# Rope tables folded with the norm weights on GpSimd, rope read from PSUM, and a new order within the tiles

### What is the reference?

```python
q = apply_rope(rms_norm(q.reshape(B, S, N_Q_HEADS, HEAD_DIM), q_norm[l]), cos, sin)   # 8 heads of 64
k = apply_rope(rms_norm(k.reshape(B, S, N_KV_HEADS, HEAD_DIM), k_norm[l]), cos, sin)  # 2 heads of 64
y_b = swa_attention(q, k, v, sinks[l]) @ w_proj_b[l]
...
# spatial_gating
vg = rms_norm(jax.nn.gelu(v).reshape(B, S, SGU_GROUPS, SGU_GROUP_DIM), v_norm)
s = jnp.einsum('gts,bnsgc->bntgc', w_causal, vc) + b_s.T[None, None, :, :, None]
return u * s.reshape(B, S, SGU_WIDTH)
...
# apply_rope(t): t1, t2 = halves of a head
return jnp.concatenate([t1 * cos - t2 * sin, t2 * cos + t1 * sin], axis=-1)
```

### What was edited?

GpSimd forms, per block, the cosine and the sine table times the norm weights of q and of k (`tab`, two buffers). The two rope multiplies read q and k from PSUM and multiply by these tables, so `scale_qk` goes; each is split in q (8 heads) and k (2 heads). The norm weight of the SGU values moves from a multiplication of the values to the addition of the bias, as its per-partition scalar. The release of the PSUM banks follows the new readers. In the orders of TensorE, ScalarE and VectorE some steps of a tile change places or are merged. Core of the diff:

```diff
@@ Mem
-        self.qkg, o = at("qkg", AB, [128, 640], F32)
+        self.tab, o = at("tab", AB, [128, 2, 2, 128], F32)
+        o = AB + 2560
@@ tensor_program, tm: release of the banks
-            W, w, out = (..., (m.Wq, 512, (m.v_tm, 12 * J + 4)), (m.Wkv, ..., (m.v_tm, 12 * J + 5)))[n]
+            W, w, out = (..., (m.Wq, 512, (m.v_tm, 12 * J + 5)), (m.Wkv, ..., (m.v_tm, 12 * J + 7)))[n]
@@ tensor_program, order of a tile (extract)
             gate(l, tau, 0, 2)
+            gate(l, tau, 1, 0)
+            branch(l, tau, 0, 1)
             if nxt:
                 u(l, tau + 1)
-            gate(l, tau, 1, 0)
-            branch(l, tau, 0, 1)
             branch(l, tau, 0, 2)
...
             gate(l, tau, 4, 0)
+            branch(l, tau, 4, 0)
             gate(l, tau, 4, 1)
-            branch(l, tau, 4, 0)
             gate(l, tau, 4, 2)
             branch(l, tau, 4, 1)
-            branch(l, tau, 4, 2)
             gate(l, tau, 5, 0)
             gate(l, tau, 5, 1)
             if len(nxt) > 2:
                 tr(l, nxt[2])
+            branch(l, tau, 4, 2)
...
+            if len(nxt) > 1:
+                fin(l, nxt[1])
             gate(l, tau, 6, 1)
-            if len(nxt) > 1:
-                fin(l, nxt[1])
...
+            wout(l, tau, 7)
             if nxt:
                 wp(l, tau + 1)
-            wout(l, tau, 7)
@@ scalar_program, order of a tile (extract)
-            if nxt:
-                u(l, tau + 1)
             gate(l, tau, 1, 0)
             if len(nxt) > 0:
                 tr(l, nxt[0])
+            if nxt:
+                u(l, tau + 1)
...
             if tau + 2 <= NMT:
-                squares(n_mix(l, tau + 2), 0, 2)
-                squares(n_mix(l, tau + 2), 2, 4)
+                squares(n_mix(l, tau + 2), 0, 4)
@@ vector_program
+    def table(J, k, q, heads):
+        return m.tab[:, J % 2, k, 64 * q:64 * q + 64].rearrange("p (h b) -> p h b", h=2).unsqueeze(1).broadcast_to([128, heads, 2, 32])
-    def scale_qk(l, o):
-        J = J0[l] + o
-        v.tensor_tensor(out=b4(m.qkg[:, 0:512], 8), in0=b4(ps[:, m.b_tm[J][1], :], 8),
-                        in1=m.rows[:, l, 0:64].unsqueeze(1).broadcast_to([128, 8, 64]), op=ALU.mult).then_inc(m.v_tm, 1)
-        v.wait_ge(m.a_tm, 6 * J + 6)
-        v.tensor_tensor(out=b4(m.qkg[:, 512:640], 2), in0=b4(ps[:, m.b_tm[J][2], 0:128], 2),
-                        in1=m.rows[:, l, 64:128].unsqueeze(1).broadcast_to([128, 2, 64]), op=ALU.mult).then_inc(m.v_tm, 1)
-    def rope_mul(l, o):
-        J, k = J0[l] + o, job_block(l, o) + 3
-        H, A, B = (x[:].rearrange("p (a h b) -> p a h b", a=10, h=2) for x in (m.qkg, m.ro, m.sqr))
-        v.wait_ge(m.v_tm, 12 * J + 5)
-        v.tensor_tensor(out=A, in0=H, in1=m.cosT[:, k, :].unsqueeze(1).unsqueeze(1).broadcast_to([128, 10, 2, 32]), op=ALU.mult).then_inc(m.v_tm, 1)
-        v.tensor_tensor(out=B, in0=H[:, :, ::-1, :], in1=m.sinT[:, k, :].unsqueeze(1).unsqueeze(1).broadcast_to([128, 10, 2, 32]),
-                        op=ALU.mult).then_inc(m.v_tm, 1)
+    def rope_mul(l, o):
+        J = J0[l] + o
+        v.wait_ge(m.p_tab, 2 * J + 2)
+        for q, c0, c1, heads in ((0, 0, 512, 8), (1, 512, 640, 2)):
+            H, A, B = (x.rearrange("p (a h b) -> p a h b", a=heads, h=2)
+                       for x in (ps[:, m.b_tm[J][1 + q], 0:c1 - c0], m.ro[:, c0:c1], m.sqr[:, c0:c1]))
+            if q:
+                v.wait_ge(m.a_tm, 6 * J + 6)
+            v.tensor_tensor(out=A, in0=H, in1=table(J, 0, q, heads), op=ALU.mult).then_inc(m.v_tm, 1)
+            v.tensor_tensor(out=B, in0=H[:, :, ::-1, :], in1=table(J, 1, q, heads), op=ALU.mult).then_inc(m.v_tm, 1)
@@ rope_add
-        v.tensor_tensor(out=b4(m.gl[:, 256:512], 4), in0=b4(m.gl[:, 0:256], 4), in1=m.rows[:, l, 128:192].unsqueeze(1).broadcast_to([128, 4, 64]),
-                        op=ALU.mult).then_inc(m.v_tm, 1)
@@ fin
-        v.tensor_tensor(out=m.sgt[:, :, 0:w], in0=b4(ps[:, m.b_fin[Q][1], 0:256], 2)[:, :, 128 - w:128], in1=m.brep[:, l, :, 128 - w:128],
-                        op=ALU.add).then_inc(m.v_fin, 1)
+        v.scalar_tensor_tensor(out=m.sgt[:, :, 0:w], in0=b4(ps[:, m.b_fin[Q][1], 0:256], 2)[:, :, 128 - w:128], scalar=m.vecs[:, l, NV - 1:NV],
+                               in1=m.brep[:, l, :, 128 - w:128], op0=ALU.mult, op1=ALU.add).then_inc(m.v_fin, 1)
@@ vector_program, order of a tile (extract)
             gated(l, tau, 4, 1)
             add1(l, tau, 4)
-            if len(nxt) > 2:
-                normed_v(l, nxt[2])
...
             if len(nxt) > 2:
                 mask(l, nxt[2], 0)
+                normed_v(l, nxt[2])
@@ gpsimd_program
+    def tables(l, o):
+        J, tau, k = J0[l] + o, tile_of(l, o), job_block(l, o) + 3
+        if o >= 4 and o == tile_jobs(l, tau)[0]:
+            p.wait_ge(m.v_mn, 8 * n_mix(l, tau) + 8)
+        if J >= 2:
+            p.wait_ge(m.v_tm, 12 * J - 24 + 7)
+        g = m.rows[:, l, 0:128].rearrange("p (q h b) -> p q h b", q=2, h=2)
+        C, S = (m.tab[:, J % 2, i, :].rearrange("p (q h b) -> p q h b", q=2, h=2) for i in range(2))
+        p.tensor_tensor(out=C, in0=g, in1=m.cosT[:, k, :].unsqueeze(1).unsqueeze(1).broadcast_to([128, 2, 2, 32]), op=ALU.mult).then_inc(m.p_tab, 1)
+        p.tensor_tensor(out=S, in0=g[:, :, ::-1, :], in1=m.sinT[:, k, :].unsqueeze(1).unsqueeze(1).broadcast_to([128, 2, 2, 32]),
+                        op=ALU.mult).then_inc(m.p_tab, 1)
...
         for o in range(4 * l, NJOB[l]):
+            if o + 1 < NJOB[l] and (o < 3 or o + 1 != tile_jobs(l, tile_of(l, o + 1))[0]):
+                tables(l, o + 1)
             power(l, o)
+            if o >= 3 and o + 1 < NJOB[l] and o + 1 == tile_jobs(l, tile_of(l, o + 1))[0]:
+                tables(l, o + 1)
```

More of the change, by code:

```diff
@@ L25 @@
 EPS = 1e-6
-NV = 8 + 8 + 2 + 44 + 132
+NV = 8 + 8 + 2 + 44 + 132 + 1
 NR = 64 * 3 + 8
@@ L320, in __init__ @@
         self.p_pow = sem("p_pow")
+        self.p_tab = sem("p_rope_tables")
         self.b_n, self.b_tm, self.b_tr, self.b_qk, self.b_fin, self.b_u, self.b_wp = {}, {}, {}, {}, {}, {}, {}
@@ L387, in tm @@
                 continue
-            W, w, out = ((m.Wsx, 256, (m.a_tm, 6 * J + 1)), (m.Wq, 512, (m.v_tm, 12 * J + 4)),
-                         (m.Wkv, 512 if o else 256, (m.v_tm, 12 * J + 5)))[n]
+            W, w, out = ((m.Wsx, 256, (m.a_tm, 6 * J + 1)), (m.Wq, 512, (m.v_tm, 12 * J + 5)),
+                         (m.Wkv, 512 if o else 256, (m.v_tm, 12 * J + 7)))[n]
             if o <= 1:
@@ L557, in tensor_program @@
     tr(0, 0)
-    tm(0, 2, 0, 1)
+    tm(0, 2, 0, 3)
     tr(0, 1)
-    tm(0, 2, 1, 3)
     qk(0, 1, 0)
@@ L583, in tensor_program @@
             if len(nxt) > 0:
-                tm(l, nxt[0], 0, 1)
-                tm(l, nxt[0], 1, 2)
-                tm(l, nxt[0], 2, 3)
+                tm(l, nxt[0], 0, 3)
             gate(l, tau, 0, 0)
@@ L609, in tensor_program @@
             if len(nxt) > 1:
-                tm(l, nxt[1], 1, 2)
-                tm(l, nxt[1], 2, 3)
+                tm(l, nxt[1], 1, 3)
             gate(l, tau, 2, 0)
@@ L660, in tensor_program @@
             branch(l, tau, 5, 2)
-            gate(l, tau, 6, 1)
             if len(nxt) > 1:
                 fin(l, nxt[1])
+            gate(l, tau, 6, 1)
             if len(nxt) > 2:
@@ L892, in scalar_program @@
     tm_v(0, 1)
+    tm(0, 2)
     tr(0, 0)
-    tm(0, 2)
     tr(0, 1)
@@ L911, in scalar_program @@
     exp(0, 3, 1)
+    squares(n_mix(0, 1), 4, 8)
     fin(0, 2)
-    squares(n_mix(0, 1), 4, 8)
     rsqrt(n_mix(0, 1))
@@ L946, in scalar_program @@
             gate(l, tau, 2, 0)
-            gate(l, tau, 2, 1)
             if len(nxt) > 1:
                 tm_v(l, nxt[1])
+            gate(l, tau, 2, 1)
             gate(l, tau, 2, 2)
@@ L991, in scalar_program @@
             if tau + 2 <= NMT:
-                squares(n_mix(l, tau + 2), 4, 6)
-                squares(n_mix(l, tau + 2), 6, 8)
+                squares(n_mix(l, tau + 2), 4, 8)
                 rsqrt(n_mix(l, tau + 2))
@@ L1104, in norm_first @@
                                    op0=ALU.mult, op1=ALU.mult).then_inc(m.v_mn, 1)
+    def table(J, k, q, heads):
+        return m.tab[:, J % 2, k, 64 * q:64 * q + 64].rearrange("p (h b) -> p h b", h=2).unsqueeze(1).broadcast_to([128, heads, 2, 32])
     def first_keys(l):
-        J, k = J0[l], job_block(l, 0) + 3
-        H, A, B = (x[:, 512:640].rearrange("p (a h b) -> p a h b", a=2, h=2) for x in (m.qkg, m.ro, m.sqr))
+        J = J0[l]
+        H, A, B = (x.rearrange("p (a h b) -> p a h b", a=2, h=2) for x in (ps[:, m.b_tm[J][1], 0:128], m.ro[:, 512:640], m.sqr[:, 512:640]))
         v.wait_ge(m.a_tm, 6 * J + 3)
@@ L1114, in first_keys @@
         v.wait_ge(m.a_tm, 6 * J + 6)
-        v.tensor_tensor(out=b4(m.qkg[:, 512:640], 2), in0=b4(ps[:, m.b_tm[J][1], 0:128], 2),
-                        in1=m.rows[:, l, 64:128].unsqueeze(1).broadcast_to([128, 2, 64]), op=ALU.mult).then_inc(m.v_tm, 2)
-        v.wait_ge(m.v_tm, 12 * J + 5)
```

(41 more changed lines are left out.)

### What does the profiler show before the change?

How to read it: one execution, slowest core, us unless ns; L and a number is a source line. 1 busy time by engine, 2 the same in 40 slices (tenths; PEclk the granted TensorE clock), 3 DMA queues, 4 the chain that set the end, 5 groups by cost and what they waited for, 6 DMA issues and landing times.

```text
span 1996.9 us, 38202 instructions; the slowest of 8 cores (1993.5 to 1996.9 us)
## 1 busy us (share of the span) xinstructions
PE 1884.7 (94%) x11829; PEld 1068.0 (53%) x11829; DVE 1387.7 (69%) x2657; ACT 990.1 (50%) x1827; POOL 168.1 (8%) x154
## 2 busy tenths in 40 slices
PE   4689999999999999999997899999999999999999
PEld 1355555555555555555544565555557555555555
DVE  4576776766496949495974767667656968677684
ACT  3555555644273626262644555555533645445452
POOL 3111010112110000000111110101121100000000
PEclk8799999999999999999998999999999999999999
DMA  9932213126995030202778021130179930212102
GB/s 177 174 65 73 65 32 96 33 65 119 189 180 140 1 106 7 86 26 70 129 131 176 4 86 55 43 96 23 64 149 182 171 99 22 83 37 68 48 22 57
DMA packets 110530, 172.14 MB, mean 86 GB/s; under 512 B 11264, under 2 KB 81152, under 8 KB 110336
## 3 DMA queue, kind: packets, MB, share of 16 engines
q0 software_dynamic: 31856, 63.41, 20.5%
q1 hardware_dynamic: 77616, 105.86, 18.1%
q10 hardware_dynamic: 864, 0.43, 0.1%
HBM read 198.43 MB, written 34.64 MB: 117 GB/s over the span
## 4 chain that ended last, share of the span: by engine, by line
PE 83%; DVE 8%; issue 4%; ACT 3%; DMA 2%; DVEq 0%; SPq 0%; POOL 0%; ACTq 0%; POOLq 0%
PE ps L533 31%; PE ps L545 15%; PE ps L490 12%; PE ps L395 8%; PE ps L520 6%; PE ps L508 4%; PE ps L468 2%; PE ps L417 1%; PE ps L371 1%; DMA Wq<-wq 1%; PE ps L430 1%; DVE ro L1162 1%; ACT L787 1%; DVE th L1232 1%; DVE sqr L1163 1%
## 5 line engine op out<-in xcount | busy, mean ns | idle before, releaser
L533 PE MATMUL ps<-hF,Wup 128*128 128x451 bf16 (+3 forms) x3520 | 650.3, 343 | 0.0
L1264 DVE SCALAR_TENSOR_TENSOR acc<-ps,vecs_s,acc 128x449 f32<-128x449 f32 (+3 forms) x880 | 531.3, 651 | 47.3 <-ACT acc L861 42.7
L861 ACT ACTIVATE acc<-ps,vecs_s 128x449 f32<-128x449 f32 (+3 forms) x440 | 308.5, 703 | 452.1 <-PE ps L533 446.9
L533 PEld LDWEIGHTS ps<-hF,Wup 128*128 128x128 bf16 x3520 | 343.1, 97 | 293.7
L490 PE MATMUL ps<-hM,Wgp 128*128 128x384 bf16 (+3 forms) x2304 | 380.3, 314 | 8.8 <-ACT th L851 8.7
L545 PE MATMUL ps<-gT,Wdn 128*128 128x449 bf16 (+3 forms) x1760 | 319.9, 342 | 0.0
L490 PEld LDWEIGHTS ps<-hM,Wgp 128*128 128x128 bf16 x2304 | 220.4, 98 | 133.8 <-issue 21.0
L545 PEld LDWEIGHTS ps<-gT,Wdn 128*128 128x128 bf16 x1760 | 170.9, 97 | 144.9 <-issue 0.9
L1232 DVE SCALAR_TENSOR_TENSOR th<-th,ps 128x384 f32<-128x384 f32 (+3 forms) x288 | 149.0, 518 | 107.3 <-PE ps L508 93.4
L851 ACT ACTIVATE th<-ps 128x384 f32<-128x384 f32 (+3 forms) x288 | 130.9, 464 | 167.3 <-PE ps L490 149.5
L1282 DVE TENSOR_TENSOR xf<-ps,xf 128x449 f32<-128x449 f32 (+3 forms) x80 | 47.0, 597 | 162.9 <-PE ps L545 135.2
(11 more groups left out here) (139 smaller groups left out, 1649.1 us busy)
## 6 DMA issues: line engine op xcount, KB each, us to landing
Wup<-wup POOLq DMA_DIRECT2D x44, 512.0 KB, 28.0
Wgp<-wgp POOLq DMA_DIRECT2D x16, 1024.0 KB, 23.8
x<-xr SPq DMA_DIRECT2D x72, 192.0 KB, 2.0
Wdn<-wdn POOLq DMA_DIRECT2D x16, 704.0 KB, 21.9
xr<-xw SPq DMA_DIRECT2D x40, 192.0 KB, 5.2
xna<-x SPq DMA_DIRECT2D x40, 192.0 KB, 4.0
xr<-x SPq DMA_DIRECT2D x40, 192.0 KB, 4.5
xn<-x SPq DMA_DIRECT2D x32, 225.5 KB, 6.0
```

The source lines that it names most:

```text
L533: i = t.matmul(ps[:, b, 0:w], lhsT=m.Wup[j][:, gv, kc, :], rhs=m.hF[:, kc, 0:w], start=(kc == 0), stop=(kc == 7))
L861: a.activation(out=m.acc[:, v % 3, gv, 0:w], in_=ps[:, (2 * v + gv) % 5, 2:2 + w], func=AF.Identity, scale=m.vecs[:, l, 62 + ch * 3 + 2:62 ...
L1264: v.scalar_tensor_tensor(out=acc, in0=ps[:, (2 * q + gv) % 5, k:k + w], scalar=m.vecs[:, l, 62 + ch * 3 + k:62 + ch * 3 + k + 1], in1=acc, ...
```

### How long did it take before?

| | us |
|---|---|
| three runs | 1998.46, 1999.52, 2236.18 |
| profiled execution, its time | 1997.89 |
| its span (slowest of 8 cores) | 1996.9 |
| TensorE busy | 1884.7 (94%) |
| VectorE busy | 1387.7 (69%) |
| ScalarE busy | 990.1 (50%) |
| GpSimd busy | 168.1 (8%) |

### What happened to the run time?

The kernel now needs 0.61% less time.

| | before | after |
|---|---|---|
| time, us (median) | 1999.52 | 1988.22 |
| ratio after to before, 95% interval | | 0.9939, 0.9925 to 0.9953 |
| span of the profiled slowest core, us | 1996.9 | 1987.2 |
| spans of the eight cores, us | 1993.5 to 1996.9 | 1976.5 to 1987.2 |
| TensorE / VectorE / GpSimd busy, us | 1884.7 / 1387.7 / 168.1 | 1883.6 / 1357.4 / 210.3 |

The account below looks back on a forecast made before the run. TensorE was taken to bound the kernel nearly everywhere, so only its waits count: 10 to 12 us at the transposes plus 2 to 4 us guessed, about 14 us off 1999.5, giving 1985 us, range 1968 to 2000.

Parts of the forecast that it names:

- a sum of about 14 us: Whole kernel: shorter TensorE waits, 10 to 12 us at the transposes plus 2 to 4 us guessed, taken off 1999.5 us.
- 38 us were said to fall away: VectorE, projections to normalised queries and keys: 1.09 us less per block, 38 us over 35 blocks.
- the wait that makes this necessary: Projections and u matmuls waiting for a PSUM bank release late by about the saved 1.09 us.
- TensorE bounds the kernel, and only its waits can be won: Mixing part: TensorE busy 119.73 of 123 us; no matmul goes, so only its waits on other engines can shorten.
- Four multiplies that read PSUM cost 1.93 us per block in place of 3.02: VectorE, per block: five instructions of 3.02 us go, four multiplies reading PSUM at 684 and 282 ns replace them.
- Of the transposes' 18.4 us some 10 to 12 go: TensorE's transposes wait 21 times for normalised queries and keys, 0.88 us on average; the shorter chain removes 10 to 12 us.
- The release of the bank of the spatial mixing (SGU) and the small reorderings give 2 to 4 us, by a guess: TensorE's 7.8 us wait for the SGU bank, with small order changes, may give 2 to 4 us more.
- the way to a slower kernel: Late PSUM release delays projections and u, transposes no earlier: some 12 us lost, 2011 us; slower by over 2%: 0.03.
- GpSimd's tables may come late: Rope multiplies on VectorE also wait for GpSimd's tables, for whose products no row has a price; no size given.

### Why was the prediction right?

The forecast was 1985 us, within 2%, by a sum of about 14 us; measured were 1988.22 us, 11.3 us off the 1999.52 us before (ratio 0.9939, 0.9925 to 0.9953).

The main cause: VectorE's path from the projections to the normalised q and k became 1.1 us shorter per block, and TensorE's transposes had been waiting for its end: 18.4 us in 21 waits before, 5.2 us in 4 after. With two unread reductions of 1.1 us per block put back ahead of the normalised values, the changed kernel took 2004.29 us and the transposes waited 20.7 us; with the same work put behind them it took 1983.79 us and they waited 4.9 us. So it is the length of the path, not VectorE's load, of which 38 us were said to fall away and whose busy time fell by 29.8 us (1387.7 to 1357.9 us on core 1). Alone the shorter path gave 4 us; the rest came only together with a later place for u, the matmuls of the spatial gating's u; the prediction named the wait that makes this necessary but gave it no price in its sum. That the sum came out near is in part luck for that reason.

Point by point:

- *TensorE bounds the kernel, and only its waits can be won.* Held in the main: on core 1 its busy time is 1884.7 us before and 1886.1 us after, while the span fell from 1996.9 to 1981.7 us. But the order of the steps moves the busy time too, a term that the prediction left out: the same 1624 matmuls of three steady tiles took 234.33 us before, 234.79 us in the changed kernel and 233.40 us with the new arithmetic and only u moved.
- *Four multiplies that read PSUM cost 1.93 us per block in place of 3.02.* Held: 684 + 680 + 279 + 279 ns are 1.92 us. The Trainium skill says, in "VectorE: DVE Perf Modes", in the section on the perf-mode tier table, that a `tensor_tensor` in fp32 runs at the same basic rate from SBUF and from PSUM. The trace agrees: from SBUF, 640 columns took 820 ns and 256 took 419 ns, 401 ns for 384 columns; from PSUM, 512 took 684 ns and 128 took 279 ns, 405 ns for 384 columns.
- *Of the transposes' 18.4 us some 10 to 12 go.* They lost 13.2 us (18.4 to 5.2), the longest wait fell from 3.2 to 1.6 us.
- *The release of the bank of the spatial mixing (SGU) and the small reorderings give 2 to 4 us, by a guess.* Mis-sized, and not a sum of its own. The wait for that bank fell from 7.8 to 2.3 us, though the addition that frees it, now with a multiplication in it, grew from 407 to 466 ns on core 1. But with the new order and the old arithmetic this wait fell to 1.6 us as well and the kernel took 2001.69 us (ratio 1.0011, 1.0001 to 1.0021): alone it brings nothing.
- *q and k hold their PSUM banks longer, and u or the projections may pay for it.* This was given as the way to a slower kernel, with the transposes no earlier. Half of it is real: the wait came, but the transposes were earlier all the same. With the new arithmetic in the old order u waited 9.2 us, 0.71 us in a steady tile, for the rope multiplies to release its bank, and the kernel took 1995.54 us: only 4 us of gain were left, though the transposes' wait had fallen to 5.4 us. Moving u alone behind one more gate and branch took that wait to 1.3 us and the time to 1983.91 us (ratio 0.9927, 0.9910 to 0.9943). The prediction took the move of u for one of the small reorderings; it is the one that keeps the gain. The Trainium skill, in "Perfetto Trace Analysis", section "Optimization Strategy", says that the same gap repeating on the engine that should be saturated can mean that there is not enough PSUM for the next tile; the trace agrees, with a gap in 11 tiles whose releaser is the last reader of the bank that u takes, and it went by taking the bank later, not by more PSUM.
- *GpSimd's tables may come late.* They did not: none of the rope multiplies shows idle time before it, and a pair of products takes 633 + 578 ns.

What is left of the forecast's 14 us against the measured 11.3 lies in the difference between cores. The median of the core spans in the profiled execution fell from about 1995 to 1981 us, but the slowest core counts. After the change the cores lie 10.7 us apart (10.7 to 11.0 over the executions behind the ratio), in the kernel before 3.4 us (3.0 to 8.8 over its executions in the ratios of the experiments).

Open stays why the changed kernel with 1.1 us of idle work behind the normalised values is 4.4 us faster than without it. Nor was it run apart how much of the shorter path is the rope multiplies' and how much the 419 ns multiplication of the SGU values that left it.

### What carries over to other kernels?

Where an engine is saturated, price a change on another engine by the waits of the first: an instruction counts if it stands between a release and the wait for it, and the same 1.1 us placed behind that point cost nothing. Do not add such waits up as gains: with the new order alone one of them shrank by 6.2 us and the kernel got no faster. When a fused operation reads PSUM for longer, look for the next taker of that bank in the written order and move it behind the new last reader; here that one move was worth 0.5% (1995.54 us, 0.9980 of the kernel before, to 1983.91 us, 0.9927 of it). Test arithmetic and order apart before calling a change the sum of its parts: here they gave -4 and +2 us alone and -11 together.

### What did the runs show of the hardware?

The cores came out further apart after the change, and the granted clock of TensorE at the passage between the layers differs with them. The same 30 us on core 2 (span 1987.2 us) and on core 4 (span 1976.5 us) of the changed kernel (PE is TensorE, PEclk its granted clock as a share of the full one):

```profile
core 2: us, PE busy (x) PEld busy (x) DVE busy (x) ACT busy (x) POOL busy (x), PEclk, DMA share, GB/s
...
1070.00:1100.00 30.00, 19.34 (x135) 11.26 (x135) 11.04 (x24) 7.07 (x19) 6.72 (x13) 0.72 0.81 140
```

```profile
core 4: us, PE busy (x) PEld busy (x) DVE busy (x) ACT busy (x) POOL busy (x), PEclk, DMA share, GB/s
...
1070.00:1100.00 30.00, 21.97 (x188) 14.93 (x188) 14.29 (x34) 11.40 (x27) 10.21 (x15) 0.89 0.59 114
```

One core was granted 0.72 and the other 0.89 of the full clock, a mixture of the two levels of 1.2 and 2.4 GHz, in a stretch where TensorE is idle for 8 to 11 of the 30 us; in the kernel before both cores show 0.77 there. From the start of the output projection of the last tile of layer 0 to that of the first tile of layer 1, core 2 takes 628.47 us and core 4 620.55 us, 7.9 of the 10.7 us between them. From 1000 to 1150 us the eight cores of the changed kernel are granted 0.93 to 0.98, and the passage is shortest on the core with 0.98 and longest on one of the two with 0.93; in the kernel before all are granted 0.94 or 0.95 there, and their passages take 623.45 to 625.66 us. With the idle work behind the normalised values the four cores at 0.98 take 617.9 to 618.4 us and the other four, at 0.94 to 0.97, 622.8 to 623.1 us. No run here sets the clock apart from the work, so how many of these microseconds are the clock's is not shown. A difference of a few us between kernels is better read from the undisturbed tiles, all at a granted clock of 1.00, than from the whole span.
